# Retention: transposes of queries, keys and outputs placed inside neighbouring projection groups; MLP: sums of squares of x after the rectification

### What is the reference?

```python
def rms_norm(x, g):
    return x * lax.rsqrt(jnp.mean(x * x, axis=-1, keepdims=True) + RMS_EPS) * g

def retention_mixer(x, positions, w_in, gn_g, w_out):      # called twice (layers 0 and 3)
    q, k, v, g = jnp.split(x @ w_in, [D_MODEL, 2 * D_MODEL, 2 * D_MODEL + RET_VDIM], axis=-1)
    q = apply_rotary(q, cos, sin)                          # 4 heads of 256
    k = apply_rotary(k, cos, sin) * (RET_DK ** -0.5)
    y = chunkwise_retention(q, k, v)                       # 4 heads of 512
    y = ((y - mean) * lax.rsqrt(var + LN_EPS)) * gn_g      # per head
    y = jax.nn.silu(g) * y
    return y @ w_out                                       # 2048 -> 1024

def squared_relu_mlp(x, w1, w2):                           # called six times, width 4096
    return jnp.square(jax.nn.relu(x @ w1)) @ w2
```

### What was edited?

In retention, TensorE turns the first four query and key blocks, computes the first tile of group 8, turns the other four, and computes the second tile; ScalarE and VectorE split tile 19 (`prepare(sec, 16)`) between their copies instead of ahead of them. Output turns 0 and 1 go ahead of group 11, into banks 0 and 1; the first output product is done for the first 128 tokens ahead of the wait for group 11's gates (`evac_a` 12) and for the other 128 behind it; turns 2 to 7 follow as before. The third and fourth head's gate and the weight splits on VectorE and ScalarE change their place accordingly. In the MLP, ScalarE rectifies right behind the split of the tile before, splits one tile behind each rectification, and takes the sums of squares of x behind the first two feeds; VectorE's factor `r2` follows its first two `low` steps.

```diff
@@ TensorE, retention
-                for b in range(8):
+                def turn_qk(b):
                     if b >= 4:
                         pe.wait_ge((qk_a if b % 2 == 0 else qk_v).sem, (qk_a if b % 2 == 0 else qk_v).at(sec, b // 2 - 1))
...
-                group(8)
+                for b in range(4):
+                    turn_qk(b)
+                pe.wait_ge(evac_a.sem, evac_a.at(sec, 7))
+                pe.wait_ge(evac_v.sem, evac_v.at(sec, 7))
+                wide(sec, 16, 512, 0, 0)
+                for b in range(4, 8):
+                    turn_qk(b)
+                wide(sec, 17, 512, 1, 0)
...
+                def turn_y(k, bank):
+                    pe.wait_ge(y_gated.sem, y_gated.at(sec, k // 2 + 1))
+                    for c in range(2):
+                        for t in range(NT):
+                            ins = pe.transpose(ps[:, bank, c * S + t * P:c * S + (t + 1) * P],
+                                               ry[:, t, (2 * k + c) * P:(2 * k + c + 1) * P], ident[:])
+                    ins.then_inc(feed_T.sem, 1)
+
+                pe.wait_ge(evac_a.sem, evac_a.at(sec, 11))
+                turn_y(0, 0)
+                turn_y(1, 1)
                 group(11)
-                def ready(k):
...
-                out_steps(sec, 8, 24, ry, ready, then)
+                pe.wait_ge(y_normed.sem, y_normed.at(sec, RH))
+                turn_y(2, 4)
+                pe.wait_ge(feed_lo.sem, feed_lo.at(sec, 2))
+                slot = tile_ready(sec, 24)
+                for t in range(NT):
+                    if t == 1:
                         pe.wait_ge(evac_a.sem, evac_a.at(sec, 12))
+                    for cc in range(2):
+                        for h in range(2):
+                            ins = down_part(slot, 0, cc, t, h, cc == 0, False)
+                ins.then_inc(used[slot], 1)
+                for k in range(3, 8):
+                    if k > 3:
+                        pe.wait_ge(feed_lo.sem, feed_lo.at(sec, k - 1))
+                    turn_y(k, 4 + k % 2)
+                    down(sec, k - 2, 22 + k)
+                last_downs(sec, 6, 30, then)
@@ ScalarE, start of a section
-                    prepare(sec, 0)
+                    if sec.kind not in MLP.split():
+                        prepare(sec, 0)
...
-                if sec.kind not in ("cf", "sc"):
+                if sec.kind in ("attn", "ret"):
                     for t in range(NT):
                         sum_x(prev, sec, t)
@@ ScalarE, MLP
                     act.activation(relu[:, t, :], ps[:, t, :], ACT.Relu).then_inc(relu_done.sem, 1)
-                prepare(sec, 1)
-                prepare(sec, 2)
+                    prepare(sec, t)
                 for k in range(2):
                     act.wait_ge(uT_ready.sem, uT_ready.at(sec, k + 1))
                     act.activation(u_h[:, k, :, :].rearrange("p a b -> p (a b)"), ps[:, 4 + k, :], ACT.Copy).then_inc(feed_hi.sem, 1)
+                for t in range(NT):
+                    sum_x(prev, sec, t)
+                prepare(sec, 2)
@@ ScalarE, retention
-                prepare(sec, 16)
                 for b in range(0, 8, 2):
+                    if b == 4:
+                        prepare(sec, 16)
...
+                evac(sec, 10, 512)
                 prepare(sec, 22)
-                evac(sec, 10, 512)
...
+                high(0)
+                high(1)
                 norm(2)
                 norm(3)
                 prepare(sec, 23)
                 prepare(sec, 24)
                 evac(sec, 11, 512)
-                for k in range(8):
...
+                for k in range(2, 8):
+                    high(k)
+                    prepare(sec, 23 + k)
@@ VectorE, MLP
+                prepare(sec, 1)
+                low(0)
+                low(1)
                 vec.wait_ge(ss_ready.sem, ss_ready.at(sec, 2))
                 step.link(ts(ms, ss, 1.0 / D, EPS, ALU.mult, ALU.add))
                 vec.reciprocal(r2, ms).then_inc(r2_ready.sem, 1)
-                prepare(sec, 1)
-                low(0)
-                low(1)
@@ VectorE, retention
                 statistics(2)
                 statistics(3)
+                low(0)
+                low(1)
                 shift(2)
                 shift(3)
                 gate(2)
                 prepare(sec, 23)
                 prepare(sec, 24)
-                for k in range(8):
-                    if k == 2:
-                        gate(3)
...
+                gate(3)
+                for k in range(2, 8):
+                    low(k)
+                    prepare(sec, 23 + k)
```

More of the change, by code:

```diff
@@ L821, in ret @@
                 pv(3)
-                group(11)
-                def ready(k):
-                    if k == 0:
-                        pe.wait_ge(y_normed.sem, y_normed.at(sec, RH))
-                    if k == 1:
-                        pe.wait_ge(evac_a.sem, evac_a.at(sec, 12))
-                    pe.wait_ge(y_gated.sem, y_gated.at(sec, k // 2 + 1))
-                out_steps(sec, 8, 24, ry, ready, then)
+                def turn_y(k, bank):
[8 more added lines that the diff above has]
+                turn_y(1, 1)
+                group(11)
+                pe.wait_ge(y_normed.sem, y_normed.at(sec, RH))
[4 more added lines that the diff above has]
+                    if t == 1:
+                        pe.wait_ge(evac_a.sem, evac_a.at(sec, 12))
+                    for cc in range(2):
[8 more added lines that the diff above has]
+                last_downs(sec, 6, 30, then)
             def cf(prev, sec, then):
@@ L1141, in ret, with high @@
                 prepare(sec, 21)
+                evac(sec, 10, 512)
                 prepare(sec, 22)
-                evac(sec, 10, 512)
+                def high(k):
+                    act.wait_ge(feed_T.sem, feed_T.at(sec, k + 1))
+                    if k >= 2:
+                        act.wait_ge(used[sec.slot(24 + k - 2)], sec.fill(24 + k - 2) + 1)
+                    for c in range(2):
+                        g = 2 * (sec.layer // 3) + (2 * k + c) // 8
+                        ins = act.activation(u_h[:, k % 2, c, :], ps[:, k if k < 2 else 4 + k % 2, c * S:(c + 1) * S], ACT.Copy,
+                                             scale=gain("gn", g, (2 * k + c) % 8))
+                    ins.then_inc(feed_hi.sem, 1)
+                high(0)
+                high(1)
                 norm(2)
@@ L1716, in ret @@
                         prepare(sec, 2 * g + 3)
-                prepare(sec, 16)
                 for b in range(1, 8, 2):
+                    if b == 5:
+                        prepare(sec, 16)
                     vec.wait_ge(qk_T.sem, qk_T.at(sec, b + 1))
@@ L1736, in ret, with low @@
                 prepare(sec, 22)
+                def low(k):
+                    vec.wait_ge(feed_hi.sem, feed_hi.at(sec, k + 1))
+                    for c in range(2):
+                        g = 2 * (sec.layer // 3) + (2 * k + c) // 8
+                        ins = stt(u_l[:, k % 2, c, :], ps[:, k if k < 2 else 4 + k % 2, c * S:(c + 1) * S], gain("gn", g, (2 * k + c) % 8),
+                                  u_h[:, k % 2, c, :].bitcast(F32), ALU.mult, ALU.subtract)
+                    ins.then_inc(feed_lo.sem, 1)
                 statistics(2)
                 statistics(3)
+                low(0)
+                low(1)
                 shift(2)
```

### What does the profiler show before the change?

How to read it: one execution, slowest core, us unless ns; L and a number is a source line. 1 busy time by engine, 2 the same in 40 slices (tenths; PEclk the granted TensorE clock), 3 DMA queues, 4 the chain that set the end, 5 groups by cost and what they waited for, 6 DMA issues and landing times.

```text
span 2089.7 us, 26278 instructions
## 1 busy us (share of the span) xinstructions
PE 2004.5 (96%) x10800; PEld 1689.2 (81%) x10800; DVE 1276.3 (61%) x1587; ACT 973.2 (47%) x1233; POOL 95.7 (5%) x124
## 2 busy tenths in 40 slices
PE   6999999999999999999998899999999999999998
PEld 5778888877888787788887688889888888778887
DVE  4755655665665665577665466666665667447564
ACT  5544443653544544454445454445354454345443
POOL 0400000030000000001100000000000000000000
PEclk9889999979999999999999999999999999999999
DMA  7503665521655564356553346655465655445561
GB/s 243 178 1 124 199 187 176 178 81 41 200 194 185 181 204 160 121 171 201 185 178 112 112 142 191 198 165 172 161 212 184 199 192 191 146 132 178 187 198 61
DMA packets 197151, 340.62 MB, mean 163 GB/s; under 512 B 6758, under 2 KB 128234, under 8 KB 197033
## 3 DMA queue, kind: packets, MB, share of 16 engines
q1 hardware_dynamic: 193024, 331.04, 48.6%
q10 hardware_dynamic: 4008, 7.90, 1.1%
HBM read 337.88 MB, written 1.05 MB: 162 GB/s over the span
## 4 chain that ended last, share of the span: by engine, by line
PE 88%; DVE 5%; ACT 5%; issue 1%; DMA 0%; POOL 0%; DVEq 0%; ACTq 0%
PE ps L484 19%; PE ps L486 18%; PE ps L485 18%; PE ps L592 13%; PE ps L590 8%; PE ps L589 2%; ACT w_hi L928 2%; PE ps L845 1%; DVE w_lo L1386 1%; PE ps L739 1%; PE ps L754 1%; ACT xT L968 1%; PE ps L747 1%; PE ps L746 1%; ACT arena L962 1%
## 5 line engine op out<-in xcount | busy, mean ns | idle before, releaser
L1386 DVE TENSOR_TENSOR w_lo<-w_raw,w_hi 128x2048 fp32r<-128x2048 f32 x316 | 728.7, 2312 | 283.1 <-ACT w_hi L928 282.6
L928 ACT ACTIVATE w_hi<-w_raw 128x2048 fp32r<-128x2048 f32 x316 | 600.6, 1912 | 127.8 <-PE ps L486 121.5
L484 PE MATMUL ps<-w_hi,u_h 128*128 128x512 f32 (+1 forms) x1056 | 419.2, 397 | 9.3 <-DVE u_l L1803 2.9
L592 PE MATMUL ps<-xT,w_hi 128*128 128x512 f32 x1176 | 419.2, 396 | 0.0
L485 PE MATMUL ps<-w_lo,u_h 128*128 128x512 f32 (+1 forms) x1056 | 413.7, 392 | 0.0
L486 PE MATMUL ps<-w_hi,u_l 128*128 128x512 f32 (+1 forms) x1056 | 413.6, 392 | 0.0
L590 PE MATMUL ps<-xT,w_lo 128*128 128x256 f32 x1344 | 347.3, 279 | 0.0
L484 PE MATMUL ps<-w_hi,xT 128*128 128x512 f32 (+2 forms) x800 | 289.1, 361 | 7.6 <-DVE w_lo L1386 5.1
L485 PE MATMUL ps<-w_lo,xT 128*128 128x512 f32 (+2 forms) x800 | 285.1, 356 | 0.0
L486 PE MATMUL ps<-w_hi,xT 128*128 128x512 f32 (+2 forms) x800 | 284.8, 356 | 0.0
L590 PEld LDWEIGHTS ps<-xT,w_lo 128*128 128x128 f32 x1344 | 253.4, 189 | 13.6
(11 more groups left out here) (202 smaller groups left out, 1852.7 us busy)
## 6 DMA issues: line engine op xcount, KB each, us to landing
w_raw<-mlp_w_dram SPq DMA_DIRECT2D x128, 1024.0 KB, 5.5
w_raw<-ret_w_in_dram SPq DMA_DIRECT2D x48, 1024.0 KB, 5.2
w_raw<-w_up_dram SPq DMA_DIRECT2D x32, 1024.0 KB, 5.6
w_raw<-w_down_dram SPq DMA_DIRECT2D x32, 1024.0 KB, 4.9
w_raw<-w_in_dram SPq DMA_DIRECT2D x16, 1024.0 KB, 7.1
w_raw<-ret_w_out_dram SPq DMA_DIRECT2D x16, 1024.0 KB, 4.9
w_raw<-cf_w_pw_dram SPq DMA_DIRECT2D x12, 1024.0 KB, 5.4
w_raw<-sc_w_in_dram SPq DMA_DIRECT2D x12, 1024.0 KB, 5.2
```

The lines of the kernel that those rows point to most:

```text
L484: pe.matmul(dst, lh, rh, start=start, stop=False)
L592: ins = pe.matmul(ps[:, bank, :], w_hi[:, slot, wsl], both, start=False, stop=kc == KC - 1)
L928: act.activation(w_hi[:, slot, :], w_raw[:, slot, :], ACT.Copy).then_inc(hi_ready[slot], 1)
L1386: tt(w_lo[:, slot, :], w_raw[:, slot, :], w_hi[:, slot, :].bitcast(F32), ALU.subtract).then_inc(lo_ready[slot], 1)
```

### What were the times without the change?

| | before |
|---|---|
| median of 3 runs | 2090.44 us |
| the profiled execution: its time, its span | 2091.79 us, 2089.7 us |
| mean granted TensorE clock | 0.971 |
| PE busy | 2004.5 us (96%) |
| DVE, ACT busy | 1276.3 us (61%), 973.2 us (47%) |
| chain that ended last | PE 88%, DVE 5%, ACT 5%, issue 1% |
| granted clock 857 to 861, 861 to 867, 867 to 880 us | 0.83, 0.54, 1.00 |
| granted clock 1783 to 1789, 1848 to 1852, 1852 to 1858 us | 0.72, 0.69, 0.64 |
| granted clock 785 to 804, 1905 to 1922 us | 1.00 |

### What was expected?

The prediction took TensorE, busy 96% of the span, to bound the kernel; 8.9 + 7.5 + 12.6 = 29 us less, with about 1 us kept back, gave 2062.5 us, range 2058 to 2071.

### Faster or slower?

The kernel now needs 1.4% less time.

| | before | after |
|---|---|---|
| median | 2090.35 us (4 runs) | 2061.15 us (4 runs, 2059.68 to 2062.25) |
| ratio after / before | | 0.9864, 95% interval 0.9849 to 0.9878 |
| span of the profiled execution | 2089.7 us | 2060.2 us |
| mean granted TensorE clock | 0.971 | 0.974 |
| granted clock, 850 to 868 us | 0.81 | 1.00 |

The change takes 29.2 us (1.4%) off the time and 29.5 us off the span.

A forecast was written before the change was run, and what follows sets the result against it.

The forecast's parts named there:

- the MLP starts: At each MLP's turn L551, TensorE's wait for the square of the first rectified half goes: 8.9 us over six MLPs.
- the query and key turns: At L800 in retention, copies hidden behind a weight tile's products save 6.2 us, plus 1.3 us for the clock: 7.5 us.
- the first output product: In each retention 6.5 us go at the first output turns; twelve products cover the gates' wait but for 0.2: 12.6 us.
- the clock term: Query and key turns, second retention: the clock was down to 0.72 around this place, estimated at 1.3 us more.
- The 1 us kept back for extra breaks: About 1 us held back from the 29 us sum for extra breaks in the product stream.
- The way to a slower time: Later splits and sums make a tile or feed late, each MLP stalls 4 us more: 2105.5 us; chance of slower 0.03.

### Why was the prediction right, and which terms were off?

The forecast was 2062.5 us (2058 to 2071), 29 us less by 8.9 for the MLP starts, 7.5 for the query and key turns and 12.6 for the first output product, with 1 us held back. Measured were 2061.15 us, 29.2 us less.

The main cause of the shorter time is that TensorE, which does the same 10800 matmuls in both kernels and is busy 96% of the span before, no longer stands still in ten places: six MLP starts and two in each retention. The waits that went were 8.9 + 6.2 + 5.6 = 20.7 us by the profile; half clock behind the retention waits and the short time to get going again make up most of the rest. Each part, put alone into the kernel before, took its own share: 0.9965, 0.9958 and 0.9946 of the time, whose product 0.9870 agrees with 0.9864 for all three.

**The MLP starts: mechanism right, size a little low.** Forecast 8.9 us, the wait at the MLP's first turn; the two traces, compared from the same TensorE instruction to the same later one (the marks), show 9.9 us. Each stall cost about 0.17 us more than the wait that the profile lists (1.68 us of time for 1.51 us of wait), since the next work also begins more slowly behind a stall: four transposes took 0.66 us behind the wait and 0.60 us without one. The prediction named two weight splits and two sums of squares together as what held the rectification up. With the sums alone moved, 2.34 us of ScalarE time, the whole 9.9 us came at these six places (2081.45 us); with the weight split alone moved the first turn was on time but the second came 0.6 us late in each MLP, and 6.5 us came by the trace (2080.62 us, which the times do not tell apart from the other). So the sums alone were enough, and the weight split was not needed.

**The query and key turns: mechanism right, size low by 1.2 us.** Forecast 7.5 us, of which 1.3 us for a lower clock in the second retention; the marks show 3.5 us in the first retention and 5.1 us in the second, 8.7 together. With this part alone the kernel took 2079.26 us and the stretch 14.44 us in both retentions. Two things make the 1.2 us. The first retention, at full clock, gained 3.5 us where its two waits add up to 3.1 us: 0.4 us for getting going again, twice, that the forecast left out. And the clock term, 1.3 us, measured 1.6 us (19.59 - 17.94); it is not tied to the second retention either, so that it fell in just one of the two in the kernel before is chance. In the five traces that keep the old turns (the kernel before, the MLP part alone, the output part alone, the sums alone, the split alone) this stretch took 17.94, 17.95 and 17.96 us three times, and 19.46 to 19.59 us seven times. Behind the same two waits of 1.32 and 1.78 us the clock fell in seven of ten cases and held in three.

**The first output product: mechanism right, size within 0.4 us.** Forecast 12.6 us, measured 12.2; with this part alone the kernel took 2076.40 us. From turn to turn TensorE had lost 6.5 us, of which the wait for group 11's gates is 2.78 us, the wait for the feed 0.84 us, and the rest mainly nine products that started 0.43 us apart instead of 0.23 us. That twelve products would cover the wait for the gates but for 0.2 us came true: between the products of the first and of the second half of the tokens lie 0.42 us in place of 0.23. When the whole product was put behind the wait for the gates, with the early turns kept, the wait of 2.87 us came back in both retentions, half clock behind it in one of them only, and the stretches grew by 4.4 and 2.7 us. The median was 2064.22 us.

**The 1 us kept back for extra breaks: about the right size, for another reason.** The parts give 30.8 us, the span 29.5. The 1.3 us net that came back are not breaks at the changed places. Most of it is the second attention block, whose code is the same: 151.8 us against 150.2, with a granted clock of 0.66 against 0.74 over 20 us in it. This follows the MLP part. In the four kernels in which the sums of squares were moved the block took 151.7 to 151.8 us and the clock was 0.66 over the 20 us that begin 115 us behind its second feed; in the other four it took 149.9 to 150.7 us and the clock was 0.74. In the kernel with the sums (and VectorE's factor) alone moved, nothing else differs ahead of this block. So of the 9.9 us of the MLP starts about 1.6 us are handed back there, which the forecast did not have. Why the clock stays down longer behind an MLP that is 1.68 us shorter is not shown. That the total came within 1.4 us of the forecast is in part luck: two terms were low by 1.0 and 1.2 us, one was high by 0.4 us, and the reserve stood in for a loss that was not foreseen.

**The way to a slower time did not occur.** Moving splits and sums behind the rectification made no tile late: the displaced work, sums of 2.3 us and a split of 1.9 us, ended ahead of its use, and no new wait appears at the changed places. From the first MLP turn to the end of each MLP the two kernels differ by under 0.1 us.

**On the clock.** The Trainium skill's page "TensorE: Matmul & The Clock Gate", section "What's actually happening", describes two levels of the granted clock, full and half, with none between, and states that the number of matmuls that one kernel runs at the low level at its start differs from run to run. The traces agree on the two levels: products start 0.23 us apart at a granted clock of 1.00 and 0.43 us apart at 0.52 to 0.54. In mid-kernel they show a like variation: the same 2.87 us stall had half clock behind it once and full clock once in one execution.

### What carries over to other kernels?

Where one engine is busy 96% of the span, list its waits with their counts: a few short stalls that recur at each section's start or seam were what this reordering took away, and the stretches around them, compared with the same work undisturbed, gained 30.8 us, against 29.5 us for the whole span. Ask of each stall which item ahead of the late operation nobody needs yet: here two sums of squares, 2.3 us of ScalarE, cost 9.9 us over six sections. Price a stall on TensorE by the stretch from mark to mark, not by the wait alone, and treat the clock's share as a chance: 1.6 us in seven of ten cases at the query and key turns here. Then look at the unchanged sections too: one of them gave back 1.6 us.

### What did the runs show of the hardware?

- Two stalls of 1.32 and 1.78 us on TensorE, with four transposes between them, were followed by half clock in seven of ten cases and by full clock in three, for the same instructions. The low clock cost 1.5 to 1.65 us each time.
- Stalls of 2.78 and 0.84 us with four transposes between them (the wait for group 11's gates and for the first feed) were followed by the low clock in all ten cases of the five traces that keep them: 0.50 over 6 us in eight, 0.72 in two.
- A single stall of 2.87 us, with four transposes ahead of it, was followed by half clock (0.52 over 3.5 us) in the first retention and by full clock (1.00) in the second, within one execution.
- Single stalls of 1.5 us (one of the six 1.35 us) at the MLP starts, with products ahead of them, were followed by a granted clock of 1.00 over the next 10 us in all six MLPs of the kernel before.
- An unchanged attention block took 149.9 to 150.7 us at a granted clock of 0.74 (20 us in it) in four kernels and 151.7 to 151.8 us at 0.66 in the four whose MLP ahead of it was shorter by 1.68 us at its start.
- The first attention block, which is the same in all eight kernels, took 162.6 to 164.7 us between the second feed of x and the next section. This spread of 2.1 us is more than what separates some of the kernels here (2081.45 and 2080.62 us), so single parts are read from marks around the change rather than from the total.
